# Expert rows of a mixture block: v rows two slots at once in 64x64 tiles, one ring of eleven buffers, a computed order for each block

## The chip, the cores and the metric

The kernel runs on one core of one Trainium2 chip. The metric is the device time of one execution in microseconds. A change of under 0.5% can't be told from none here.

## What is computed

The input is x, 1024 tokens of 1024 float32 numbers. The layer has two halves, and everything is float32.

```python
h = rmsnorm(x, pre_mix_g) * (1 + sc1) + sh1
q, k, v, qi, ki, wi, z, xbc, dt = split(h @ w_in)
attn = dsa_attention(rope(q), rope(k), v, rope(qi), rope(ki), wi)   # scores of an index pick the 256 best keys of a token
ssd = ssd_mixer(z, xbc, dt, ...)                                    # chunked state-space scan, chunks of 128
x = x + g1 * rmsnorm(concat(attn, ssd) @ w_out, post_mix_g)
h = rmsnorm(x, pre_ffn_g) * (1 + sc2) + sh2
# expert half, for blocks of 128 tokens
q = (h @ w_q).reshape(128, 8, 2, 64)
s = einsum('thid,hikd->thik', q, sub_keys)                          # 2 x 128 keys for each of 8 heads
sv, si = top_k(s, 16); fv, eidx = top 16 of the 16 x 16 sums, with their expert numbers
act = gelu(einsum('thkd,td->thk', u[eidx], h)) * softmax(fv)
x = x + g2 * rmsnorm(einsum('thk,thkd->td', act, v[eidx]), post_ffn_g)
```

So each token picks 8 x 16 = 128 experts, and for each it needs one row of u and one row of v (1024 float32, 4 KB each). A slot is one of the 128 places. For one slot of a block of 128 tokens, one indirect DMA gathers 128 rows (512 KB), a token to each partition. There are 8 x 128 slots, so 1024 gathers of u and 1024 of v.

## The kernel before

The program has three parts. First (0 to about 404 us) comes the projection: `w_in` is applied to all eight blocks of 128 tokens, and a part of the result is spilled to DRAM. Then comes the mixing of block 0 alone (attention, scan, `w_out`, choice of experts). Then follow eight block turns. In turn b the expert rows of block b are worked through, and the mixing of block b+1 is woven in between them. The last turn has no mixing. The mixing of block b attends to nb = b+1 blocks of keys, so it grows from turn to turn.

The roles in a turn are fixed, and each engine works its queue in order:

- GpSimd (POOL) issues every gather, L609 for u and L625 for v. A gather waits until the buffer that it fills is free.
- VectorE (DVE) takes each u row and forms its dot product with the token's vector (L1414). It does most of the mixing too, the search for 256 keys above all (32 pairs of `max` L1261 and `match_replace` L1264).
- ScalarE (ACT) applies gelu for 16 slots, and for each v slot it makes a diagonal 128x128 matrix of the slot's weights (`diag`, L806).
- TensorE (PE) adds a v slot into the sum `VB` (two PSUM banks): two float32 products of a 128x128 diagonal with 512 columns (L1047). Each float32 product is issued as two MATMUL records, so a slot has four.

u rows use a ring of six buffers (`UR = 6`), v rows one of four (`VR = 4`), diagonals one of four (`GR = 4`). A v slot can start only when the gelu of its group of 16 is done, so 75 v slots of a block (`LEFT`, kind "w") are carried into the next turn.

The order is the same on all engines. `plan` turns a table `PHASES` into a list of steps ("u", "w" or "v", slot, stage). The stage is a number on the scale of the mixing generators: each `yield` in them names a stage, and `weave.upto(stage)` runs the mixing up to it. The stages are 0 to 28 the convolution and the scan, 28 to 38 the index scores, 38 to 116 the search, 116 to 144 the eight attention heads, 144 to 162 `w_out` and the queries of the experts, and 162 to 207 the choice of experts. Six of the turns use the one list `LOOP`. In it the carried v slots mostly stand in the search ("(116, 8, 51, 0)": 8 u and 51 carried v).

The other users of PSUM: scores use two banks (`SB`), transposes two (`TB`), and `OB` and `XB` one each. When a sum is complete, `finish` (ACT L784, DVE L1382 to L1385) scales it in PSUM and adds it to x.

The issue of a v slot on TensorE is this:

```python
dg.wait(pe, b, n + 1 - back)                       # its diagonal
pe.wait_ge(v_in[r], ...)                           # its rows
for j in range(2):
    last = te.matmul(VB[:, j * 512:(j + 1) * 512], diag[n % GR],
                     v_ring[r][:, j * 512:(j + 1) * 512], start=(n == 0), stop=(n == SLOTS - 1))
```

## Time and profile before

| | |
|---|---|
| median of 3 runs | 3962.09 us (3955.24 to 3978.26) |
| profiled execution, its time | 3975.52 us |
| its span | 3973.9 us |
| granted TensorE clock, mean | 0.905 |
| PE busy | 3065.3 us (77%) |
| DVE busy | 2518.2 us (63%) |
| POOL busy | 2300.2 us (58%) |
| ACT busy | 848.5 us (21%) |
| moved by DMA | 1157.96 MB, mean 291 GB/s |

A line number is that of the kernel before. A group of instructions is given with its count, its busy time (overlaps counted once) and the mean of one, then the idle time of its engine just before it with what ended that. Matmuls overlap in their records, so a busy PE is not one at its peak. A turn begins when GpSimd copies the block's expert numbers (L600). The turns begin at 564, 857, 1281, 1705, 2136, 2566, 3008 and 3438 us.

### The profile page before, as it was taken

Reading aid. Unit: us, or ns where it says so; the run is one execution under the profiler, and the core shown is the slowest. Engines: PE = TensorE matmul, PEld = TensorE weight load, DVE = VectorE, ACT = ScalarE, POOL = GpSimd, SP = SyncE. Lnnn points to the kernel's source line nnn. Section 1 sums busy time; section 2 is a strip of 40 time slices with the busy share of each in tenths; the row PEclk is TensorE's granted clock in tenths of the full one; section 3 lists DMA queues with packets and bytes.
Section 4 is the critical chain, followed back from the end, with each engine's and each line's share of the span. In section 5 each row is a group of like instructions: output and inputs, shape, how many; then the busy total and the mean of one; then the engine's idle time right before and its main releaser. Section 6 shows DMA issues by size and latency. Waiting matters only on the chain.

```text
span 3973.9 us, 33726 instructions
## 1 busy us (share of the span) xinstructions
PE 3065.3 (77%) x9284; PEld 1487.2 (37%) x9284; DVE 2518.2 (63%) x5223; ACT 848.5 (21%) x1840; POOL 2300.2 (58%) x2125
## 2 busy tenths in 40 slices
PE   8999516868777877878787877787777878886767
PEld 5667412423243323433343334332443335332222
DVE  2423378785577657866777777877786887614441
ACT  1111202212222222121222222232212222111111
POOL 1000027765686657765776568655876477657774
PEclk9999657889889997999799988999899988999999
DMA  7421339988999889988998889988998799889997
GB/s 273 138 69 58 117 116 350 342 297 290 326 340 327 305 302 367 331 308 275 337 341 319 286 319 332 341 282 294 335 330 309 264 324 351 310 287 343 376 392 252
DMA packets 326537, 1157.96 MB, mean 291 GB/s; under 512 B 36805, under 2 KB 46021, under 8 KB 324297
## 3 DMA queue, kind: packets, MB, share of 16 engines
q0 software_dynamic: 296416, 1078.63, 76.1%
q1 hardware_dynamic: 29930, 77.18, 5.4%
q8 instruction: 73, 1.20, 0.1%
q14 instruction: 118, 0.97, 0.1%
HBM read 1140.98 MB, written 14.68 MB: 291 GB/s over the span
## 4 chain that ended last, share of the span: by engine, by line
PE 36%; DMA 27%; issue 15%; DVE 10%; POOL 7%; ACT 3%; POOLq 0%; ACTq 0%; SPq 0%; DVEq 0%
DMA ring<-in_peer_v,idxv 20%; PE ps L1047 19%; DMA ring<-in_peer_u,idxu 6%; PE ps L881 5%; POOL ring L609 4%; DVE ring L1414 4%; PE ps L889 3%; POOL ring L625 3%; PE ps L1014 2%; PE ps L1026 1%; PE ps L968 1%; PE ps L827 1%; PE ps L979 1%; PE ps L845 1%; PE ps L985 1%
## 5 line engine op out<-in xcount | busy, mean ns | idle before, releaser
L1047 PE MATMUL ps<-ring,diag 128*128 128x512 f32 x4096 | 2071.1, 645 | 718.0 <-DMA ring<-in_peer_v,idxv 551.7
L1414 DVE CUSTOM_DVE_ANT_0 ring<-ring,HX 128x1024 f32<-128x1024 f32 x1024 | 1245.7, 1223 | 893.8 <-DMA ring<-in_peer_u,idxu 884.4
L625 POOL DMA_INDIRECT ring<-in_peer_v,idxv x1024 | 1109.3, 1083 | 756.9 <-PE ps L1047 519.0
L1047 PEld LDWEIGHTS ps<-ring,diag 128*128 128x128 f32 x4096 | 764.3, 201 | 1886.5 <-issue 1276.6
L609 POOL DMA_INDIRECT ring<-in_peer_u,idxu x1024 | 1164.2, 1137 | 331.6 <-issue 275.3
L806 ACT ACTIVATE diag<-ident,wgt 128x128 f32<-128x128 f32 x1024 | 392.4, 398 | 1398.4 <-PE ps L1047 1374.0
L881 PE MATMUL ps<-W,ring 128*128 128x512 f32 (+4 forms) x640 | 206.7, 481 | 1.8 <-ACT ring L660 1.8
L600 POOL COPY idxu<-idxn 128x128 uint32<-128x128 uint32 x8 | 2.8, 355 | 308.3 <-DVE gn L1375 282.9
L1261 DVE MAX8 mx<-W 128x8 f32<-128x384 f32 (+5 forms) x192 | 171.6, 894 | 5.4
L1264 DVE MATCH_REPLACE8 W<-mx,W 128x384 f32<-128x384 f32 (+5 forms) x192 | 168.1, 876 | 0.0
L593 POOL DMA_DIRECT2D HX<-in_x x7 | 3.7, 531 | 256.9 <-DVE HX L1108 256.9
L881 PEld LDWEIGHTS ps<-W,ring 128*128 128x128 f32 x640 | 110.9, 192 | 98.4 <-issue 86.0
L827 PE MATMUL ps<-ident,W 128*128 128x128 f32 x288 | 60.3, 351 | 100.4 <-ACT W L748 100.0
L1026 PEld LDWEIGHTS ps<-W 128*128 128x128 f32 x1024 | 121.6, 197 | 13.1 <-issue 9.9
L1026 PE MATMUL ps<-W 128*128 128x128 f32 x1024 | 121.9, 281 | 2.2 <-ACT W L769 2.2
L1014 PE MATMUL ps<-W 128*128 128x512 f32 x256 | 119.8, 624 | 1.1 <-ACT W L758 1.1
L889 PEld LDWEIGHTS ps<-ring,W 128*128 128x128 f32 x1024 | 116.3, 193 | 2.5 <-issue 2.5
L889 PE MATMUL ps<-ring,W 128*128 128x128 f32 x1024 | 116.8, 277 | 0.0
L979 PE MATMUL ps<-KV,W 64*128 64x512 f32 (+3 forms) x192 | 94.6, 606 | 6.0 <-DVE W L1231 3.0
L827 PEld LDWEIGHTS ps<-ident,W 128*128 128x128 f32 x288 | 41.5, 176 | 139.2 <-ACT W L748 114.1
L985 PE MATMUL ps<-KV,W 128*128 128x64 f32 x576 | 89.0, 311 | 5.7 <-ACT W L755 5.7
L755 ACT COPY W<-ps 128x128 f32<-128x128 f32 (+7 forms) x64 | 40.9, 639 | 243.5 <-PE ps L985 233.3
(243 smaller groups left out, 2184.8 us busy)
## 6 DMA issues: line engine op xcount, KB each, us to landing
ring<-in_w_ada SPq DMA_DIRECT2D x32, 512.0 KB, 4.5
ring<-in_peer_u,idxu POOLq DMA_INDIRECT x1024, 6.2
ring<-in_peer_v,idxv POOLq DMA_INDIRECT x1024, 5.8
spill<-ring SPq DMA_DIRECT2D x8, 1280.0 KB, 4.5
ring<-in_w_ada SPq DMA_DIRECT2D x8, 1024.0 KB, 6.9
W<-spill SPq DMA_DIRECT2D x16, 512.0 KB, 5.7
W<-in_w_in SPq DMA_DIRECT2D x3, 2048.0 KB, 15.9
W<-in_w_in SPq DMA_DIRECT2D x1, 4128.0 KB, 24.8
```

What stands on the lines that cost most here:

```text
L609: pool.indirect_dma_start(out=u_ring[r], out_offset=None, in_=peer_u[0], in_offset=bass.IndirectOffsetOnAxis(ap=idxu[:, n:n + 1], axis=0), ...
L625: pool.indirect_dma_start(out=v_ring[r], out_offset=None, in_=peer_v[0], in_offset=bass.IndirectOffsetOnAxis(ap=idxv[:, n:n + 1], axis=0), ...
L806: sc.activation(diag[n % GR], ident, ACT.Copy, scale=wgt[:, n:n + 1]).then_inc(dg.sem, 1)
L827: last = te.transpose(dst[:, i * P:(i + 1) * P], src[:, i * P:(i + 1) * P], ident)
L881: last = te.matmul(bank(i)[:, at:at + width], hT[:, k, :], w_in_sb[:, k, col:col + width], start=(k == 0), stop=(k == KC - 1))
L889: last = te.matmul(bank(6 + t // 4)[:, t % 4 * P:(t % 4 + 1) * P], w_in_sb[:, k, C_XBC + t * P:C_XBC + (t + 1) * P], hT[:, k, :], start=(k ...
L1014: last = te.matmul(SB[:, j * 512:(j + 1) * 512], mixT[:, k, :], w_out_sb[:, k, j * 512:(j + 1) * 512], start=(k == 0), stop=(k == KC - 1))
L1026: last = te.matmul(SB[:, h * P:(h + 1) * P], w_q_sb[:, k, h * P:(h + 1) * P], h2T[:, k, :], start=(k == 0), stop=(k == KC - 1))
L1047: last = te.matmul(VB[:, j * 512:(j + 1) * 512], diag[n % GR], v_ring[r][:, j * 512:(j + 1) * 512], start=(n == 0), stop=(n == SLOTS - 1))
L1261: found = steps.count(ve.max(mx8, scores))
L1264: replaced = steps.count(ve.match_replace(scores, mx8, scores, TAKEN))
L1414: ve.tensor_tensor_reduce(u_ring[r], u_ring[r], h2c, 1.0, 0.0, ALU.mult, ALU.add, dots[:, n:n + 1]).then_inc(dot.sem, 1)
```

## The change

- **v slots in pairs.** TensorE is used as four tiles of 64x64. Tokens 0 to 63 (`TOP`) and 64 to 127 (`LOW_HALF`) of two slots are four independent products. They go to four places: the even slot's to its own half of the partitions, the odd slot's to the other half, one 64-row half to `VT` and the other to `VL` (two banks each). A diagonal is 64 columns wide (`ident2` is two 64x64 unit matrices one above the other), and there are eight of them. At the end `fold` (ACT) copies the crossed halves to SBUF, `add_halves` (DVE) adds them, and `scale_sum` does what `finish` did, from SBUF.
- **One ring.** u and v rows share eleven buffers, in the order of the plan over all turns. Gather g waits until the row of gather g-11 is used. The expert numbers are held twice.
- **A plan for each turn.** `plan(nb, carried, carry)` gives each section a share of the turn and spreads u rows and v pairs through it. Carried v slots are 42, 50, 56, 62, 66, 70 and 70. So the turns gather 214, 248, 250, 250, 252, 252, 256 and 326 rows (181, six times 256, and 331 before).
- **Mixing in four banks.** `SB` and `TB` stay, and the smaller users share them. The attention's transposed probabilities go through one bank, four blocks of keys at a time (`turns`). The order of a head on TensorE is now: wait for the exponentials, transpose, scores of the next head, second transpose, values.
- **DVE.** Scaling, masking and maximum of a head's scores are one instruction and a small negation. The causal mask is added to 128 columns only.
- Loops over blocks are written out.

```diff
-UR = 6
-VR = 4
-GR = 4
+RING = 11
+GR = 8
+PAIRS = SLOTS // 2
 SHORT = TOPK // P
-V_USED = SLOTS + 1
...
+ROW_US = 1.42
+DOT_US = 1.31
+CARRY = (0, 42, 50, 56, 62, 66, 70, 70, 0)
...
+def sections(nb):
+    if nb == 0:
+        return ()
+    wide = 0.16 + 0.133 * nb
+    index, select = (8.4 * wide, 64 * wide + 4) if nb > SHORT else (0.0, 0.5)
+    return ((8, 9, 9), (28, 11, 26), (38, index, 1.2 * index), (116, select, select),
+            (144, 8 * (wide + 0.2) + 2, 8 + 6 * nb), (162, 9, 48), (207, 58, 58))
...
+def plan(nb, carried, carry):
+    rows_u, rows_v = SLOTS, SLOTS + carried - carry
+    total = rows_u + rows_v
+    span = total * ROW_US
+    parts = sections(nb) or ((207, 0.0, span),)
+    low, high = 0.0, 50.0
+    for _ in range(50):
+        k = (low + high) / 2
+        low, high = (k, high) if sum(max(w, k * d) for _, d, w in parts) < span else (low, k)
+    walls = [max(w, low * d) for _, d, w in parts]
+    walls = [w * span / sum(walls) for w in walls]
+    room = list(walls)
+    steps, nu, nv = [], 0, 0
+    ready_at, gap_until, start, want_u, want_all = {}, 0, -1.0, 0.0, 0.0
+    carried_left = carried
+    for (end, _, _), wall, free in zip(parts, walls, room):
+        base_u, base_all = want_u, want_all
+        want_u += rows_u * free / sum(room) * (1 if nb else LEAD)
+        want_all += total * wall / span
+        want_all = max(want_all, min(want_u, rows_u))
+        first = nu + nv
+        last = end == parts[-1][0]
+        while nu + nv < (total if last else round(want_all)):
+            done = (nu + nv - first + 1) / max(want_all - first, 1)
+            at = len(steps)
+            can_u = nu < rows_u
+            if nv < carried_left:
+                can_v = True
+            else:
+                slot = nv - carried_left
+                can_v = nv < rows_v and at >= ready_at.get(slot // PK, END) and (slot or at >= gap_until)
+            behind = nu - (base_u + (want_u - base_u) * min(done, 1.0))
+            if can_v and (not can_u or behind >= 0):
+                back = nv < carried_left
+                slot = nv - carried_left + (SLOTS if back else 0)
+                nv += 2
+                if nv == carried_left:
+                    gap_until = len(steps) + FOLD_GAP
+                steps.append(["v", int(back), slot, 0.0])
+            elif can_u:
...
+    for what, later in (("fold", 1), ("add", 2), ("square", 3), ("scale", 5), ("commit", 14)):
+        at.setdefault(last + later, []).append((what, 0))
+    assert final or (29 <= steps[last][3] and steps[last + 14][3] < 143)
...
+def turns(nb):
+    return [(lo, min(lo + 4, nb)) for lo in range(0, nb, 4)]
+TURNS = tuple(HEADS * len(turns(b + 1)) for b in range(NB))
...
-        VB, SB, TB, OB, XB = bank(0, 2), bank(2, 2), bank(4, 2), bank(6), bank(7)
+        VT, VL, SB, TB = bank(0, 2), bank(2, 2), bank(4, 2), bank(6, 2)
+        XT, BT, CB, YD = bank(4), bank(5)[:, 0:256], bank(5)[:, 256:512], bank(6)
+        YO, SN, DT = bank(4), bank(5), bank(7)
+        PB, OB = bank(6), bank(7)
+        TOP, LOW_HALF = slice(0, P // 2), slice(P // 2, P)
...
+        PLANS = [plan(0 if b == NB - 1 else b + 2, CARRY[b], CARRY[b + 1]) for b in range(NB)]
+        ORDER, PLACE = [], {}
+        for b in range(NB):
+            for kind, back, n, _ in PLANS[b]:
+                for m in ((n,) if kind == "u" else (n, n + 1)):
+                    PLACE[kind, b - back, m] = len(ORDER)
+                    ORDER.append((kind, b - back, m))
+        def landed(kind, b, n):
+            g = PLACE[kind, b, n]
+            return row_in[g % RING], 16 * (g // RING + 1), rows[g % RING]
...
+            def room(g):
+                if g >= RING:
+                    kind, b, n = ORDER[g - RING]
+                    if kind == "u":
+                        dot.wait(pool, b, n + 1)
+                    else:
+                        vused.wait(pool, b, n // 2 + 1)
+                    pool.sem_inc(s_room, 1)
+            def gather(kind, b, n, table, index):
+                room(PLACE[kind, b, n])
+                sem, _, buf = landed(kind, b, n)
+                pool.indirect_dma_start(out=buf, out_offset=None, in_=table[0],
+                                        in_offset=bass.IndirectOffsetOnAxis(ap=index[:, n:n + 1], axis=0)).then_inc(sem, 16)
...
+                for kind, back, n, _ in PLANS[b]:
                     if kind == "u":
-                        r = n % UR
-                        if n >= UR:
-                            dot.wait(pool, b, n - UR + 1)
-                            pool.sem_inc(s_room, 1)
-                        pool.indirect_dma_start(
-                            out=u_ring[r], out_offset=None, in_=peer_u[0],
-                            in_offset=bass.IndirectOffsetOnAxis(ap=idxu[:, n:n + 1], axis=0),
-                        ).then_inc(u_in[r], 16)
+                        gather("u", b, n, peer_u, idxu[b % 2])
                     else:
-                        back = SLOTS if kind == "w" else 0
                         if n == 0:
-                            vused.wait(pool, b, 0)
-                            pool.sem_inc(s_room, 1)
-                            pool.tensor_copy(idxv, idxn).then_inc(idxc.sem, 1)
+                            vused.wait(pool, b - 1, 0)
+                            pool.tensor_copy(idxv[b % 2], idxn).then_inc(idxc.sem, 1)
                             idxc.wait(pool, b, 2)
                             pool.sem_inc(s_room, 1)
-                        r = n % VR
-                        if n >= VR:
-                            vused.wait(pool, b, n - VR + 1 - (V_USED if back else 0))
-                            pool.sem_inc(s_room, 1)
-                        pool.indirect_dma_start(
-                            out=v_ring[r], out_offset=None, in_=peer_v[0],
-                            in_offset=bass.IndirectOffsetOnAxis(ap=idxv[:, n:n + 1], axis=0),
-                        ).then_inc(v_in[r], 16)
-            experts(0, FIRST)
-            with pool.Fori(1, NB - 1) as b:
-                experts(b, LOOP)
-            experts(NB - 1, FINAL)
+                        gather("v", b - back, n, peer_v, idxv[(b - back) % 2])
+                        gather("v", b - back, n + 1, peer_v, idxv[(b - back) % 2])
...
-                for h in range(HEADS + 1):
-                    if h < HEADS:
-                        yield 118 + 3 * h
-                        smax.wait(act, b, h + 1)
-                        sc.activation(RL[h % 2][:, 0:nk], RL[h % 2][:, 0:nk], ACT.Exp, bias=negmax[:, h:h + 1],
-                                      accum_out=psums[:, h:h + 1]).then_inc(sexp.sem, 1)
-                    yield 119 + 3 * h
-                    if h < HEADS:
-                        ptps.wait(act, b, h + 1)
-                        if h:
-                            av.wait(act, b, h)
-                        sc.copy(PT.rearrange("p a n -> p (a n)")[:, 0:nk], TB[:, 0:nk]).then_inc(ptc.sem, 1)
...
+            def fold(b):
+                vused.wait(act, b, PAIRS)
+                sc.copy(fsum[TOP, :], VT[LOW_HALF, :])
+                sc.copy(fsum[LOW_HALF, :], VL[TOP, :]).then_inc(folded.sem, 1)
+            def square(b):
+                fadded.wait(act, b, 1)
+                sc.activation(h2n, fsum, ACT.Square, accum_out=stat[:, 3:4]).then_inc(frsum.sem, 1)
...
+                        if n >= GR or b - back:
+                            vused.wait(act, b - back, (n - GR) // 2 + 1)
+                        for m in (n, n + 1):
+                            sc.activation(diag[m % GR], ident2, ACT.Copy, scale=wgt[:, m:m + 1]).then_inc(dg.sem, 1)
...
+                def turn_probs(h, i):
+                    ptc.wait(pe, b, len(cuts) * h + i)
+                    lo, hi = cuts[i]
+                    turn(PB, RL[h % 2][:, lo * P:hi * P], hi - lo).then_inc(ptps.sem, 1)
...
                 scores(0)
                 for h in range(HEADS):
                     yield 118 + 3 * h
+                    sexp.wait(pe, b, h + 1)
+                    turn_probs(h, 0)
                     if h < HEADS - 1:
                         scores(h + 1)
-                    sexp.wait(pe, b, h + 1)
-                    if h:
-                        ptc.wait(pe, b, h)
-                    turn(TB, RL[h % 2], nb).then_inc(ptps.sem, 1)
-                    if h:
-                        yield 119 + 3 * h
-                        values(h - 1)
-                yield 142
-                values(HEADS - 1)
+                    if len(cuts) > 1:
+                        turn_probs(h, 1)
+                    yield 119 + 3 * h
+                    values(h)
...
+            def two_slots(b, n):
+                if n == 0:
+                    fadded.wait(pe, b, 0)
+                dg.wait(pe, b, n + 2)
+                bufs = []
+                for m in (n, n + 1):
+                    sem, value, buf = landed("v", b, m)
+                    pe.wait_ge(sem, value)
+                    bufs.append(buf)
+                for j in range(2):
+                    cols = slice(j * 512, (j + 1) * 512)
+                    for m, half, dst, outs in ((0, TOP, VT, TOP), (0, LOW_HALF, VL, LOW_HALF),
+                                               (1, TOP, VT, LOW_HALF), (1, LOW_HALF, VL, TOP)):
+                        last = te.matmul(dst[outs, cols], diag[(n + m) % GR][half, :], bufs[m][half, cols],
+                                         start=(n == 0), stop=(n == SLOTS - 2))
+                last.then_inc(vused.sem, 1)
...
-                    steps(ve.tensor_tensor(scores, scores, mask, ALU.add))
+                    steps(ve.tensor_tensor(scores[:, nk - P:nk], scores[:, nk - P:nk], causal, ALU.add))
...
-                    ve.scalar_tensor_tensor(out=RL[h % 2][:, 0:nk], in0=SB[:, 0:nk], scalar=HD ** -0.5, in1=unseen,
-                                            op0=ALU.mult, op1=ALU.add).then_inc(sread.sem, 1)
+                        ptps.wait(vec, b, len(turns(nb)) * (h - 1))
+                    ve.tensor_tensor_reduce(RL[h % 2][:, 0:nk], SB[:, 0:nk], unseen, HD ** -0.5, TAKEN,
+                                            ALU.add, ALU.max, rowmax[:, h:h + 1]).then_inc(sread.sem, 1)
...
-                    ve.tensor_reduce(negmax[:, h:h + 1], RL[h % 2][:, 0:nk], AX.X, ALU.max, negate=True)\
+                    ve.tensor_scalar(negmax[:, h:h + 1], rowmax[:, h:h + 1], -1.0, None, ALU.mult)\
...
+            def add_halves(b):
+                folded.wait(vec, b, 1)
+                ve.tensor_tensor(fsum[TOP, :], fsum[TOP, :], VT[TOP, :], ALU.add)
+                ve.tensor_tensor(fsum[LOW_HALF, :], fsum[LOW_HALF, :], VL[LOW_HALF, :], ALU.add).then_inc(fadded.sem, 1)
+            def scale_sum(b):
+                xcommit.wait(vec, b, 1)
+                frms.wait(vec, b, 1)
                 pert(ve.reciprocal(stat[:, 3:4], stat[:, 3:4]))
-                pert(ve.scalar_tensor_tensor(out=VB, in0=VB, scalar=stat[:, 3:4], in1=P2,
+                pert(ve.scalar_tensor_tensor(out=fsum, in0=fsum, scalar=stat[:, 3:4], in1=P2,
                                              op0=ALU.mult, op1=ALU.mult))
-                ve.tensor_tensor(x1c, x1c, VB, ALU.add).then_inc(xfin.sem, 1)
-            def experts(b, plan_steps, weave):
-                at = moments(plan_steps)
+                ve.tensor_tensor(x1c, x1c, fsum, ALU.add).then_inc(xfin.sem, 1)
```

## Rows read from the trace of the kernel before

**Rows 1.** The page: busy time, share of the span, instructions; and the chain that ended last
```profile
PE 3065.3 (77%) x9284; PEld 1487.2 (37%) x9284; DVE 2518.2 (63%) x5223; ACT 848.5 (21%) x1840; POOL 2300.2 (58%) x2125
PE 36%; DMA 27%; issue 15%; DVE 10%; POOL 7%; ACT 3%; POOLq 0%; ACTq 0%; SPq 0%; DVEq 0%
```

**Rows 2.** Busy time by stretch, turns 1, 6, 7; last: clock, DMA share, GB/s
```profile
857.00:1281.00 424.00, 329.11 (x870) 146.23 (x870) 288.27 (x663) 96.78 (x216) 284.69 (x259) 0.89 0.90 322
...
3008.00:3438.00 430.00, 351.67 (x1026) 165.03 (x1026) 346.15 (x660) 108.73 (x212) 287.57 (x259) 0.92 0.89 313
3438.00:3974.00 536.00, 396.61 (x821) 146.54 (x820) 164.38 (x271) 88.38 (x219) 341.78 (x332) 0.96 0.91 328
```

**Rows 3.** Groups of POOL in turns 1 to 6 (857 to 3438 us)
```profile
L609 POOL DMA_INDIRECT ring<-in_peer_u,idxu x768 | 885.5, 1153 | 249.9 <-issue 209.4 <-PE ps L1047 25.8 <-DVE dots L1414 10.6
L625 POOL DMA_INDIRECT ring<-in_peer_v,idxv x768 | 839.3, 1093 | 584.8 <-PE ps L1047 398.1 <-issue 163.1 <-DVE dots L1414 18.7
```

**Rows 4.** Who waited for whom in turn 6: us, times, longest
```profile
POOL ring L625 <- PE ps L1047: 69.4, 50, 4.8
DVE ring L1414 <- DMA ring<-in_peer_u,idxu: 65.8, 44, 11.4
```

**Rows 5.** L625: time from issue to landing, least, median, most
```profile
DMA to landing us min/median/max: 4.1/5.8/8.6
```

**Rows 6.** Groups of PE in turn 6: the v slots
```profile
L1047 PE MATMUL ps<-ring,diag 128*128 128x512 f32 x512 | 258.9, 647 | 63.5 <-DMA ring<-in_peer_v,idxv 41.3 <-ACT diag L806 21.7
```

**Rows 7.** PE in order of time, turn 6, index scores of 64 rows: start, us
```profile
3074.37 2.00 PE L968 MATMUL ps<-KV,W 64*128 64x512 f32 x8
3077.46 1.98 PE L968 MATMUL ps<-KV,W 64*128 64x512 f32 x4 [1.10 <-ACT W L742]
```

**Rows 8.** POOL in order of time, the boundary of turns 5 and 6
```profile
3007.94 0.29 POOL L600 COPY idxu<-idxn 128x128 uint32<-128x128 uint32 x1 [4.42 <-issue]
3009.06 0.97 POOL L609 DMA_INDIRECT ring<-in_peer_u,idxu  x1 [0.83 <-POOL idxu L600]
```

**Rows 9.** A dot product on DVE and a gather on POOL at one time
```profile
3013.57 1.23 DVE L1414 CUSTOM_DVE_ANT_0 ring<-ring,HX 128x1024 f32<-128x1024 f32 x1 [11.43 <-DMA ring<-in_peer_u,idxu]
3014.07 1.54 POOL L609 DMA_INDIRECT ring<-in_peer_u,idxu  x1 [0.30 <-issue]
```

**Rows 10.** Busy time by stretch and groups of POOL, 3600 to 3900 us
```profile
3700.00:3800.00 100.00, 69.45 (x136) 24.58 (x135) 46.97 (x79) 13.86 (x36) 76.60 (x71) 0.95 0.99 374
3800.00:3900.00 100.00, 72.28 (x150) 25.45 (x149) 46.03 (x77) 15.17 (x40) 72.56 (x73) 1.00 1.00 385
...
L609 POOL DMA_INDIRECT ring<-in_peer_u,idxu x112 | 119.1, 1063 | 35.2 <-issue 25.2 <-PE ps L1047 10.0
L625 POOL DMA_INDIRECT ring<-in_peer_v,idxv x102 | 107.2, 1051 | 39.7 <-issue 19.1 <-PE ps L1047 17.8 <-DVE dots L1414 2.1
```

**Rows 11.** Groups of DVE in turn 6
```profile
L1278 DVE SCALAR_TENSOR_TENSOR W<-ps,W 128x1024 f32<-128x1024 f32 x8 | 9.8, 1222 | 4.5 <-PE ps L979 4.4
L1282 DVE TENSOR_REDUCE negmax<-W 128x1 f32<-128x1024 f32 x8 | 9.7, 1216 | 0.0
```

**Rows 12.** PE in order of time, block 0's attention: two heads' scores
```profile
448.11 0.79 PE L979 MATMUL ps<-KV,W 64*128 64x128 f32 x2
...
449.71 0.58 PE L979 MATMUL ps<-KV,W 64*128 64x128 f32 x1
```

**Rows 13.** The end: last gather, last v slots, square, store
```profile
3957.84 0.95 POOL L625 DMA_INDIRECT ring<-in_peer_v,idxv  x1 [0.77 <-PE ps L1047]
...
3959.26 1.96 PE L1047 MATMUL ps<-ring,diag 128*128 128x512 f32 x4 [0.51 <-DMA ring<-in_peer_v,idxv]
...
3961.51 3.67 PE L1047 MATMUL ps<-ring,diag 128*128 128x512 f32 x8 [0.30 <-DMA ring<-in_peer_v,idxv]
...
3965.28 1.02 ACT L784 ACTIVATE W<-ps 128x1024 f32<-128x1024 f32 x1 [7.75 <-PE ps L1047]
...
3970.88 0.35 SPq L527 DMA_DIRECT2D out_x<-HX  x1
```

More of the change, by code:

```diff
@@ new lines, in plan @@
+def plan(nb, carried, carry):
[38 more added lines that the diff above has]
+            elif can_u:
+                if nu % PK == PK - 1:
+                    ready_at[nu // PK] = len(steps) + 5
+                steps.append(["u", 0, nu, 0.0])
+                nu += 1
+            else:
+                assert nv < rows_v
+                ready_at = {h: 0 for h in range(HEADS)}
+                gap_until = 0
+                continue
+            steps[-1][3] = start + (end - start) * min(done, 1.0)
+        start = float(end)
+    assert nu == rows_u and nv == rows_v
+    steps[-1][3] = 207.0
+    return [tuple(step) for step in steps]
@@ L125, in wait @@
         value = self.at(b, k)
-        if not (isinstance(value, int) and value == 0):
+        if value > 0:
             eng.wait_ge(self.sem, value)
@@ L436, in hybrid_block @@
         xout = sig("x_out", 16)
[L437 to L438 removed]
+        row_in = [sem(f"row_in{r}") for r in range(RING)]
         vstep = sem("vector_steps")
@@ L505, in _ @@
             late_loads(3, 0, 2)
-            with sp.Fori(4, NB - 1) as b:
+            for b in range(4, NB - 1):
                 store_staging(b)
@@ L539, in _ @@
             x_load(1)
-            with sp.Fori(1, NB - 1) as b:
+            for b in range(1, NB - 1):
                 xbc_load(b + 1)
@@ L695, in _ @@
                 project(b, True)
-            with act.Fori(4, NB - 1) as b:
+            for b in range(4, NB - 1):
                 project(b, True)
@@ L907, in _ @@
                 project(b, True)
-            with pe.Fori(4, NB - 1) as b:
+            for b in range(4, NB - 1):
                 project(b, True)
@@ L1053, in _ @@
             Weave(mixing(0, 1)).upto(END - 1)
-            experts(0, FIRST, Weave(mixing(1, 2)))
-            for b in range(1, NB - 1):
-                experts(b, LOOP, Weave(mixing(b + 1, b + 2)))
-            experts(NB - 1, FINAL, Weave(iter(())))
+            for b in range(NB - 1):
+                experts(b, Weave(mixing(b + 1, b + 2)))
+            experts(NB - 1, Weave(iter(())))
         @block.vector
@@ L1167, in _ @@
                 project(b, True)
-            with vec.Fori(4, NB - 1) as b:
+            for b in range(4, NB - 1):
                 ropes.begin()
```

289 lines of the change are left out of this document (138 added, 151 removed).

## The prediction

> **What bounds the kernel now.** I start with the page. No engine is near full: TensorE 77%, VectorE 63%, GpSimd 58%. The chain that ended last hops between TensorE (36%) and DMA (27%) [rows 1], so the engines hand one limit around. The next view is busy time by stretch. Turns 1 and 6 last 424 and 430 us, though VectorE's work in them is 288 and 346 us [rows 2]. So VectorE does not set them, and something common to all six does: their 256 gathers. A row costs 430 / 256 = 1.68 us.
>
> GpSimd issues them, so its groups come next. In turns 1 to 6 a gather takes 1.153 us (u) or 1.093 us (v), mean 1.12 [rows 3], and 0.30 us lie between two gathers that wait for nothing [rows 9]. Unhindered, a row would cost 1.42 us. GpSimd's idle time in these turns is 249.9 + 584.8 = 835 us, of which 1536 x 0.30 = 461 are those gaps. The other 374 us, 62 in each turn, are waits for a free buffer, nearly all for TensorE at L1047 and before v gathers (398.1 us with the gaps, [rows 3]; turn 6 alone 69.4 [rows 4]). On the other side of the ring VectorE waits 65.8 us in turn 6 for u rows that were issued late behind those v rows [rows 4].
>
> Why v buffers come free late can be worked out. A v row holds its buffer from issue to landing, 5.8 us [rows 5], then for its matmuls, 258.9 / 128 = 2.0 us [rows 6], and 0.3 us until the next issue: 8.1 us. Four buffers give one v row every 2.0 us at best, and TensorE itself needs 2.0 us for each, so where v rows are dense neither allows 1.42.
>
> **v slots in pairs.** Before, a slot is four MATMUL records on the whole array. Now each of four tiles gets four records for two slots. The trace has no 64-column tile, but it has 64-row ones: the index scores of one head take 1.98 us for four records, and those of two heads, one on rows 0 to 63 and one on 64 to 127, take 2.00 us for eight [rows 7]. So row halves run fully at one time, even where all four records of the first head stand ahead of the second head's. For column halves there is no row. The bounds are 2.0 us a pair (all four tiles at once) and eight records in a row, 8 x 0.43 + 0.2 = 3.6 us (only row halves at once; four records take 1.96 us and eight 3.67 [rows 13], so a step is 0.43 and a stream ends 1.96 - 4 x 0.43, about 0.2, later). Sixteen in a row, 7.0 us, is excluded by rows 7. I take 2.0: the tiles of two column halves share no output partition, and the nearest row shows tiles as independent. TensorE in turn 6 is then 64 x 2.0 = 128 us for v and 351.7 - 258.9 = 93 us for the rest, 221 of some 380. It is no longer in front.
>
> The Trainium skill, "TensorEngine Tiling (Array Packing)", section Key Properties, says that different tiles load weights and multiply in parallel; the trace agrees for row halves, and no row shows column halves. By it a pair costs the 2.0 us taken here.
>
> **One ring of eleven.** A v pair holds its first buffer 5.8 + 1.45 + 2.0 + 0.3 = 9.6 us, 6.6 rows at 1.45 us. A u row holds less. Eleven buffers leave 4.4 rows, 6.4 us, for an engine that comes late. So most of the 62 us a turn go. What is late next is GpSimd's own issue. It is not constant: the last gather, with VectorE idle, takes 0.95 us [rows 13], and one issued during a dot product 1.54 [rows 9]. The excess is 1.12 - 0.95 = 0.17 in turns 1 to 6. The same dots in a turn of 380 instead of 430 us meet more gathers: 0.17 x 430 / 380 = 0.20. Pace: 0.95 + 0.20 + 0.30 = 1.45 us. Bounds: 1.42 (no more excess) and 1.50.
>
> DMA allows this. Turn 1 moved 322 GB/s at a share of 0.90 [rows 2], 358 at full; a turn of 250 rows and 2.4 MB of other loads and stores is 133.5 MB, 373 us. From 3800 to 3900 us it moved 385 GB/s at 1.00 [rows 10], 347 us. My turns below are about 380.
>
> **The last turn.** From 3600 to 3900 us the v and u rows already alternate with no mixing: 112 + 102 gathers in 300 us, 1.40 each, DMA share 0.99 to 1.00 [rows 10]. The whole turn takes 536 us now, since its first stretch is carried v slots on four buffers. I take 326 x 1.40 = 456 us; bounds 1.36 and 1.45.
>
> **VectorE.** In turn 6: 346 us, less eight reductions of 1.22 (9.7), less two masks that shrink from 1.2, as any pass of that width, to about 0.3 (1.8), plus some 2 for the small operations and 2.5 for adding the halves: 339 us. It waits 430 - 346 - 66 = 18 us for other engines' mixing now [rows 2, 4, 11]. 357 us is under GpSimd's 256 x 1.45 + 5 = 376, but close; in turn 1 it is 300 against 365.
>
> **Attention heads.** The probabilities go through one bank in two parts, so a head has two rounds between TensorE and ScalarE, and the next head's scores now come after the first transposes. In the turns that lies beside gathers, inside the 6.4 us of slack. In block 0 it is bare: a head takes 449.71 - 448.11 = 1.60 us [rows 12] and I add 1.0 (0.79 for the scores no longer hidden, and a handover): 8 us in all, between 0 and 12. The memory cleared, the masks made and the loops written out lie under the projection or behind GpSimd's 58%: nothing.
>
> **Boundary and end.** GpSimd idles 4.4 us before it copies the expert numbers and 0.8 + 0.3 around the copy [rows 8], 5 more than a normal gap, seven times. It stays, as the copy still waits for the choice of experts. The end is 3973.9 - 3957.8 = 16 us after the last gather [rows 13]; two copies and two adds of about 1 us come into it: 20.
>
> **Sum, for the profiled execution.** Start 564 + 8 = 572. Turns 0 to 6 have 1722 gathers: x 1.45 = 2497. Boundaries 7 x 5 = 35. For stalls longer than the slack I leave 12 us a turn of the 62, 84 in all; that is a choice between 0 and 25. Last turn 456, end 20. Together 3664 us, 310 less than the span of 3974. The profiled execution took 3975.5 us, 13 more than the median of 3962, so the median forecast is about 3650.
>
> Own range: with 1.42, no stalls and 1.36 it is 572 + 2445 + 35 + 443 + 20 = 3515, less 13; with 1.50, 25 us a turn and 1.45 it is 572 + 2583 + 35 + 175 + 473 + 20 = 3858, less 13. All terms at one end together are unlikely: 3560 to 3740.
>
> **Rivals.**
>
> A, the forecast, 3650: 0.58. A0, as A with hardly a stall, 3550: 0.06. For it: in the last turn the pace of 1.40 is reached already with the small rings.
>
> B, VectorE becomes the bound in the late turns, 3740: 0.14. Each turn spreads its u rows evenly, so VectorE and the gathers wait for each other at 95% of load. If its 18 us of foreign waits become 40 to 50, turns 4 to 6 last 390 to 400 and the earlier ones 390: 90 more. Against it: turns 1 to 3 have 50 us and more of room.
>
> C, column halves do not run at once, 3810: 0.12. A pair costs 3.6 us, 1.8 a row. TensorE has 64 x 3.6 + 93 = 323 us in a turn, and in stretches of carried v rows (some 60 a turn) it sets 1.8 instead of 1.45: 21 us in each of seven turns, 147, and some more in the last. Nearly the same would come from another mechanism: if a record could not start before those ahead of it in the queue, each tile's second record would hold back the next tile's first, eight steps of 0.43 us a pair. Rows 7 speak against that one: the second head's four records would start with the first head's fourth, and the eight take 6 x 0.43 + 0.6 = 3.2 us; they took 2.00. So the chance is nearly all for the column halves. The Trainium skill, "TensorE: Matmul & The Clock Gate", Part 3, The mechanism, states that order (matmuls start and end in program order); here the trace differs, and by the rule a pair would be at least 3.4 us.
>
> D, slower, 4090: 0.06. One ring in strict order ties u rows to v rows. In the attention stage TensorE waits in its queue for ScalarE's exponentials and two copies of each head, with a v pair behind it. If that keeps a pair 15 us instead of under 6.4, about 9 us are lost in each of 8 heads of six turns, 430 us: 3650 + 440. It decides from 7 us lost a head. For it: one stalled row now blocks both kinds. Against it: today's longest wait of GpSimd for TensorE in turn 6 is 4.8 us [rows 4], with a tighter ring.
>
> E, no change, 3950: 0.04. DMA would be full at the share of 0.90. Against it: rows 10.
>
> **Range and chances.** A0, A, B and most of C are faster by over 0.5% (about what a measurement can tell from no change), together 0.90; E 0.04; D 0.06. The range takes in A0, A, B and C: 3535 to 3850.
>
> **What would show it.** In the profile after, a v pair's sixteen records take about 2.0 us when TensorE is not waiting (C: 3.6). GpSimd's busy share rises to about 65%, and its waits for TensorE in turns 1 to 6 fall from 424 us to under 100. Turns 1 to 6 last 370 to 395 us, the last 470 to 480. DMA moves 340 to 350 GB/s in them. VectorE's share in turn 6 passes 88%. The forecast fails if gathers get slower than 1.2 us each, or if GpSimd's waits move to VectorE's dots (B) or stay on TensorE (C, D).

## The result and the profile after

The median of four runs is 3855.3 us (3847.6 to 3859.0) against 3968.4 for the kernel before. The ratio is 0.9714, 95% interval 0.9679 to 0.975. The change makes the kernel faster by 2.9%, and the forecast of 3650 was for 8%. The measured time lies 5 us above the range given (3535 to 3850).

The page of the kernel after, in the lines that answer to [rows 1]:

```profile
PE 2490.6 (65%) x13380; PEld 1098.2 (29%) x13380; DVE 2458.9 (64%) x5304; ACT 735.9 (19%) x1871; POOL 2352.1 (61%) x2128
PE 34%; issue 17%; DVE 16%; DMA 15%; POOL 14%; ACT 4%; POOLq 0%; ACTq 0%; SPq 0%; DVEq 0%
```

TensorE lost 575 us of busy time, and only 121 us of span went with it. Busy time by stretch shows where. These are turns 1, 6 and 7 (columns as in [rows 2]):

```profile
918.00:1313.00 395.00, 240.02 (x1321) 91.08 (x1318) 283.66 (x673) 78.56 (x204) 297.22 (x251) 0.75 0.92 336
2965.00:3405.00 440.00, 283.50 (x1534) 116.24 (x1529) 331.85 (x672) 95.61 (x221) 289.29 (x258) 0.74 0.87 311
3405.00:3853.00 448.00, 262.89 (x1600) 72.28 (x1600) 172.40 (x282) 67.25 (x220) 322.09 (x328) 0.78 0.97 385
```

The last turn fell from 536 to 448 us (476 with the end were forecast) and moves 385 GB/s. Turn 1 fell from 424 to 395. Turn 6 did not fall at all (430, now 440), and turns 3 to 5 stand at 418, 422 and 422. Since no engine is full over a whole turn, the turn has to be cut into the sections of the mixing. First the kernel before, turn 6: the search for 256 keys, the eight heads, and `w_out`. The columns are length, then busy PE, PEld, DVE, ACT, POOL, then clock, DMA share and GB/s:

```profile
3095.00:3202.30 107.30, 92.44 (x203) 35.94 (x202) 91.50 (x115) 19.28 (x48) 56.66 (x58) 1.00 0.81 271
3202.30:3296.20 93.90, 66.89 (x258) 38.95 (x257) 78.42 (x120) 31.62 (x46) 74.00 (x59) 0.78 0.92 327
3296.20:3335.10 38.90, 33.38 (x68) 14.06 (x66) 30.80 (x51) 8.40 (x16) 30.37 (x29) 0.83 0.99 367
```

The same three sections of the kernel after:

```profile
3041.30:3167.60 126.30, 68.00 (x336) 17.31 (x328) 125.37 (x183) 11.01 (x38) 95.12 (x84) 0.63 0.94 338
3167.60:3248.80 81.20, 67.42 (x356) 37.72 (x360) 40.28 (x77) 34.09 (x64) 39.71 (x39) 0.77 0.75 257
3248.80:3286.20 37.40, 29.11 (x136) 10.52 (x128) 17.11 (x27) 7.55 (x18) 17.49 (x18) 0.91 0.68 238
```

In the search VectorE is busy 125.4 of 126.3 us. It had 8 dot products there by the old list and has 42 by the new plan. GpSimd is hardly less full: its gathers take 95.1 us, and 84 gaps of 0.304 us make it 120.7. In the heads and in `w_out` VectorE is busy 40 of 81 and 17 of 37 us, and GpSimd gathers too little for DMA (shares 0.75 and 0.68, where they were 0.92 and 0.99). The even order filled the section in which VectorE was nearly full, and left out those in which it had room.

Two more stretches belong to this picture, the search of turn 5 and the choice of experts in turn 6:

```profile
2615.30:2731.70 116.40, 62.85 (x283) 15.45 (x276) 110.40 (x173) 10.22 (x35) 94.90 (x71) 0.59 0.92 321
3318.90:3405.10 86.20, 45.99 (x236) 11.67 (x232) 83.11 (x288) 11.59 (x35) 64.54 (x52) 0.64 0.88 311
```

In turn 5 VectorE has 6 us to spare in the search, and GpSimd has none: 94.9 us of gathers and 71 gaps of 0.304 us are 116.5 of 116.4 us. A gather there takes 1.34 us on average, against 1.14 in turn 6. The choice of experts is a second section full of VectorE (83.1 of 86.2 us); before the change it lasted 73.1 us.

TensorE in order of time in turn 6 shows the pairs:

```profile
3013.07 3.62 PE L1134 MATMUL ps<-ring,diag 64*64 64x512 f32 x16 [3.00 <-DMA ring<-in_peer_v,idxv]
3016.62 1.98 PE L1045 MATMUL ps<-KV,W 64*128 64x512 f32 x4
3018.53 1.95 PE L1134 MATMUL ps<-ring,diag 64*64 64x512 f32 x16
```

Sixteen records take 1.95 us at the full granted clock (1.00 from 3018.5 to 3020.4 us), so the column halves do run at one time. The same sixteen take 3.62 us after a wait of 3 us, at a granted clock of 0.51: that is almost wholly the lower of the two clock levels (1.2 instead of 2.4 GHz). The mean granted clock of the run fell from 0.905 to 0.763.

GpSimd's groups in turns 1 to 6, to be read beside [rows 3]:

```profile
L677 POOL DMA_INDIRECT ring<-in_peer_u,idxu x769 | 911.7, 1186 | 460.7 <-issue 215.3 <-PE ps L1134 215.3 <-DVE dots L1511 24.7
L677 POOL DMA_INDIRECT ring<-in_peer_v,idxv x740 | 844.6, 1141 | 244.9 <-issue 212.8 <-DVE dots L1511 17.1 <-PE ps L1134 12.3
```

A gather takes 1.16 us on average. The waits of 1509 gathers are 460.7 + 244.9 - 1509 x 0.304 = 247 us, 41 a turn, where 62 were before and 12 were forecast. In the search of turn 6 they are 9 us, in the heads 29, most of them for TensorE. There GpSimd has run ahead by the eleven rows of the ring and waits until the mixing lets TensorE and VectorE reach the next row.

### The profile page after: what moved, and what is told of

Its sections match the earlier page's. It is cut to its first block, busy times and chain, and to the rows that moved or that the text cites. A ratio compares the mean times of both kernels' runs of the same rounds, so it can differ in the third digit from the quotient of the medians.

```text
span 3852.7 us, 39973 instructions
## 1 busy us (share of the span) xinstructions
PE 2490.6 (65%) x13380; PEld 1098.2 (29%) x13380; DVE 2458.9 (64%) x5304; ACT 735.9 (19%) x1871; POOL 2352.1 (61%) x2128
## 4 chain that ended last, share of the span: by engine, by line
PE 34%; issue 17%; DVE 16%; DMA 15%; POOL 14%; ACT 4%; POOLq 0%; ACTq 0%; SPq 0%; DVEq 0%
POOL ring L677 14%; PE ps L1134 11%; DMA ring<-in_peer_v,idxv 10%; DVE ring L1511 5%; DMA ring<-in_peer_u,idxu 5%; PE ps L957 5%; PE ps L965 3%; PE ps L1096 3%; PE ps L1108 3%; PE ps L903 2%; PE ps L1056 2%; PE ps L1070 2%; DVE W L1353 1%; DVE mx L1350 1%; PE ps L921 1%
## 5 line engine op out<-in xcount | busy, mean ns | idle before, releaser
L1134 PE MATMUL ps<-ring,diag 64*64 64x512 f32 x8192 | 1457.2, 847 | 1162.8 <-DMA ring<-in_peer_v,idxv 902.9
L1511 DVE CUSTOM_DVE_ANT_0 ring<-ring,HX 128x1024 f32<-128x1024 f32 x1024 | 1239.5, 1221 | 528.7 <-DMA ring<-in_peer_u,idxu 521.1
L677 POOL DMA_INDIRECT ring<-in_peer_u,idxu x1024 | 1190.5, 1163 | 552.2 <-issue 285.3
L677 POOL DMA_INDIRECT ring<-in_peer_v,idxv x1024 | 1134.6, 1108 | 352.2 <-issue 289.3
L1134 PEld LDWEIGHTS ps<-ring,diag 64*64 64x64 f32 x8192 | 380.2, 176 | 2144.4 <-issue 1703.5
L882 ACT ACTIVATE diag<-ident,wgt 128x64 f32<-128x64 f32 x1024 | 278.5, 337 | 571.7 <-PE ps L1134 561.6
L869 ACT ACTIVATE dots<-dots 128x16 f32<-128x16 f32 x64 | 13.8, 216 | 882.8 <-DVE dots L1511 882.6
L1369 DVE CUSTOM_DVE_ANT_0 W<-ps,W 128x128 f32<-128x128 f32 (+7 forms) x64 | 48.5, 757 | 193.4 <-PE ps L1056 193.3
L965 PEld LDWEIGHTS ps<-ring,W 128*128 128x128 f32 x1024 | 116.5, 194 | 2.5 <-issue 2.5
L903 PE MATMUL ps<-ident,W 128*128 128x128 f32 x288 | 63.5, 338 | 73.1 <-ACT W L815 70.2
L1070 PE MATMUL ps<-KV,W 128*128 128x64 f32 x576 | 98.8, 330 | 17.7 <-ACT W L822 17.7
L1056 PE MATMUL ps<-KV,W 64*128 64x512 f32 (+3 forms) x192 | 105.6, 670 | 6.3 <-DVE W L1322 6.3
```

Source lines behind the costliest of these rows:

```text
L677: pool.indirect_dma_start(out=buf, out_offset=None, in_=table[0], in_offset=bass.IndirectOffsetOnAxis(ap=index[:, n:n + 1], axis=0)).then_ ...
L882: sc.activation(diag[m % GR], ident2, ACT.Copy, scale=wgt[:, m:m + 1]).then_inc(dg.sem, 1)
L965: last = te.matmul(bank(6 + t // 4)[:, t % 4 * P:(t % 4 + 1) * P], w_in_sb[:, k, C_XBC + t * P:C_XBC + (t + 1) * P], hT[:, k, :], start=(k ...
L1056: last = te.matmul(SB[:, part], qT[half, h // 2, :], kT[half, part], start=True, stop=True)
L1070: last = te.matmul(OB[:, h * HD:(h + 1) * HD], PT[:, j, :], vv[:, j, h // 4 * HD:(h // 4 + 1) * HD], start=(j == 0), stop=(j == nb - 1))
L1134: last = te.matmul(dst[outs, cols], diag[(n + m) % GR][half, :], bufs[m][half, cols], start=(n == 0), stop=(n == SLOTS - 2))
```

## The experiments

Each kernel ran on a chip beside the kernel before, and the ratio to it is what is compared. Three theories stood at the outset: (1) the placing of rows, above all of u rows, against the sections; (2) TensorE's clock; (3) GpSimd's issue of a gather.

### u rows by VectorE's room (e1_room)

```diff
-    room = list(walls)
+    room = [max(w - d, 0.0) for w, (_, d, _) in zip(walls, parts)]
```

> Only the placing of u rows changes: a section gets u rows by the time that the plan leaves VectorE after its mixing (wall less mixing), not by its whole wall. Turn 6 then has 30 instead of 42 u rows in the search (56 instead of 42 v), and 60 instead of 37 in the heads and w_out. Theory 1 (the search is set by VectorE, which is 99% busy there, while the heads and w_out leave it idle): the search of turn 6 falls from 126 to about 112 us, turns 3 to 6 lose 8 to 15 us each, total 3800 to 3830. Theory 2 (TensorE's clock, which is granted half in many stretches, sets the time): no change within 15 us. Theory 3 (the issue of gathers by GpSimd, 1.17 us and 0.30): no change.

Measured: 3787 us, ratio 0.9514 (0.9474 to 0.9554), 2.0 points better than the change. Turn 6 falls from 440 to 410 us. Its three sections:

```profile
3003.30:3122.40 119.10, 62.62 (x416) 18.12 (x412) 117.64 (x164) 20.94 (x58) 90.59 (x84) 0.85 0.98 363
3122.40:3188.50 66.10, 56.00 (x296) 33.95 (x292) 46.58 (x89) 23.41 (x41) 45.31 (x38) 0.84 0.89 323
3188.50:3224.10 35.60, 20.46 (x72) 7.93 (x64) 26.34 (x44) 8.62 (x14) 25.76 (x21) 0.84 0.79 283
```

The search is 7 us shorter and still all VectorE; the heads are 15 us shorter, with v pairs taken out of them. The gain is larger than the forecast for it. Only an order of rows changed, so theory 1 holds for this part. Whether the heads gained by the pairs that left them or by the clock (0.84 for 0.77) was not parted.

### More rows in the heads and w_out as well (e2_walls)

```diff
-            (144, 8 * (wide + 0.2) + 2, 8 + 6 * nb), (162, 9, 48), (207, 58, 58))
+            (144, 8 * (wide + 0.2) + 2, 10 + 8 * nb), (162, 9, 62), (207, 58, 58))
-    room = list(walls)
+    room = [max(w - d, 0.0) for w, (_, d, _) in zip(walls, parts)]
```

> As e1_room, and the plan takes 10 + 8 nb for the heads and 62 for w_out and the queries, as the profile shows them, instead of 8 + 6 nb and 48, so more rows of both kinds stand there and fewer in the search and the choice. Theory 1: the turns come near the mean load, turn 6 from 440 to 400 us, total 3700 to 3780. Theory 2 and 3: within 20 us of the changed kernel, 3855.

Measured: 3712 us, ratio 0.9318 (0.9272 to 0.9365). That is inside theory 1's 3700 to 3780. Turns 1 to 6 now last 381, 391, 392, 390, 390 and 406 us. Turn 6's sections:

```profile
2928.50:3035.70 107.20, 63.52 (x468) 20.05 (x468) 105.50 (x142) 23.37 (x66) 70.96 (x73) 0.87 0.93 350
3035.70:3118.20 82.50, 70.95 (x260) 43.91 (x252) 59.71 (x112) 25.84 (x42) 61.69 (x51) 0.61 0.89 321
3118.20:3161.30 43.10, 19.80 (x56) 8.64 (x56) 34.37 (x60) 8.63 (x14) 35.17 (x27) 0.70 0.92 330
```

The heads take 82.5 us with 51 gathers begun, and took 81.2 with 38 in the kernel after. So 13 more rows there cost 1 us. The clock in them is lower (0.61 against 0.77), and TensorE has fewer records (260 against 356) and is busy 71 of the 82.5 us. So this run doesn't show that the clock costs nothing there. Of the 34 us that turn 6 gained, 19 lie in the search and 14 in the choice of experts, which now has fewer dots as well:

```profile
3190.40:3262.20 71.80, 44.17 (x320) 13.29 (x320) 65.11 (x255) 14.74 (x46) 52.06 (x47) 0.89 0.93 352
```

### Zeros to keep TensorE busy (e4_warm)

```diff
+                if n:
+                    for half, dst, outs in ((TOP, VT, TOP), (LOW_HALF, VL, LOW_HALF),
+                                            (TOP, VT, LOW_HALF), (LOW_HALF, VL, TOP)):
+                        zero = ident[half, HP:P] if half is TOP else ident[half, 0:HP]
+                        te.matmul(dst[outs, 0:512], zero, P2[half, 0:512], start=False, stop=False)
                 dg.wait(pe, b, n + 2)
```

> Ahead of each v pair's waits TensorE multiplies zeros for half a pair's length (eight records in four tiles, about 1.0 us at the full clock), added into the open sum, so that it idles less. Theory 2 (clock): the granted clock rises from 0.76 to 0.85 or more, the pairs in waiting stretches take 2 instead of 3.6 us, total 3780 or less. Theory 1: the clock rises but the turns stay, 3850 to 3880, as TensorE has room outside the heads; there the dummies cost up to 8 us a turn.

Measured: the clock rose to 0.847, and the time to 3888 us, ratio 0.9764 (0.973 to 0.9797). The search of turn 6:

```profile
3069.00:3195.30 126.30, 73.60 (x492) 23.01 (x484) 125.37 (x185) 10.81 (x37) 92.94 (x83) 0.84 0.94 338
```

At a clock of 0.84 instead of 0.63 it lasts the same 126.3 us, with VectorE at the same 125.4. Theory 2 falls as the cause of the missing gain there. The dummies take time of their own, so this run does not say what the lower clock costs in the heads.

### The pairing undone (e5_single)

```diff
-                for j in range(2):
-                    cols = slice(j * 512, (j + 1) * 512)
-                    for m, half, dst, outs in ((0, TOP, VT, TOP), (0, LOW_HALF, VL, LOW_HALF),
-                                               (1, TOP, VT, LOW_HALF), (1, LOW_HALF, VL, TOP)):
-                        last = te.matmul(dst[outs, cols], diag[(n + m) % GR][half, :], bufs[m][half, cols],
+                for m in range(2):
+                    for j in range(2):
+                        cols = slice(j * 512, (j + 1) * 512)
+                        last = te.matmul(VT[:, cols], diag[(n + m) % GR], bufs[m][:, cols],
```

(The fold is one copy, and the diagonals are four of 128 columns.)

> The pairing is undone: each v slot is again two products of a 128x128 diagonal, in the new order, ring and plan (two slots are still released together; four diagonals). Theory 1: pairing matters where TensorE is the bound, in the heads (9 to 18 pairs by 2 us: 20 to 30 us a turn) and hardly in the search: 3950 to 4050. Theory 2: since single slots keep the clock up, two slots take 4.0 instead of 2.0 to 3.6 us and little is lost: 3855 to 3920. If the ring and the order alone were what gained: 3855.

Measured: 4041 us, ratio 1.0149 (1.010 to 1.0197). So the new order and ring with single slots are slower than the kernel before, and undoing the pairing costs 4.4 points, some 175 us. The price is that of the whole edit: the diagonals are also four instead of eight, and two slots still give up their buffers together. TensorE's v slots in turn 6, beside [rows 6]:

```profile
L1128 PE MATMUL ps<-ring,diag 128*128 128x512 f32 x513 | 267.2, 673 | 91.1 <-DMA ring<-in_peer_v,idxv 69.9 <-ACT diag L877 21.2
```

In turn 6 its search lasts the same 126.2 us again, and the heads 89 and `w_out` 45 instead of 81 and 37. In this turn the pairing gains outside the search, which is full of VectorE's work.

### Still fewer u rows in the search (e6_search)

```diff
-    room = [max(w - d, 0.0) for w, (_, d, _) in zip(walls, parts)]
+    room = [max(w - d, 0.0) * (0.4 if end == 116 else 1.0) for w, (end, d, _) in zip(walls, parts)]
```

> As e2_walls, with the search's share of u rows cut to 0.4 of it: turn 6 has 10 u and 64 v rows in the search instead of 19 and 56, and the heads and w_out get them. If VectorE sets the search (mixing about 82 us, 1.25 for each dot), turn 6's search falls from 107 to 95 to 98 us and the total to 3660 to 3690. If the limit has moved to GpSimd's issue or to the heads, where VectorE then has 46 dots beside its mixing, what the search gives is lost there: 3700 to 3720.

Measured: 3706 us, ratio 0.931 (0.9262 to 0.9357), the same as e2_walls. The search of turn 6 fell to 99 us, `w_out` grew to 47:

```profile
2932.70:3031.80 99.10, 65.20 (x508) 20.42 (x504) 97.05 (x123) 23.20 (x67) 67.52 (x71) 0.91 0.96 365
3031.80:3111.00 79.20, 66.22 (x268) 40.94 (x260) 63.07 (x119) 26.73 (x42) 61.09 (x49) 0.65 0.94 341
3111.00:3157.80 46.80, 17.52 (x40) 8.21 (x40) 37.45 (x62) 6.86 (x11) 38.34 (x28) 0.68 0.86 295
```

What the search gave was taken elsewhere: the whole no longer answers to u rows moved out of the search.

### Eight buffers instead of eleven (e7_ring8)

```diff
-RING = 11
+RING = 8
```

(With the plan of e2_walls; the memory of eleven stays set aside.)

> As e2_walls, with eight of the eleven buffers used. The forecast's working gave a v pair 9.6 us of hold, 6.6 rows at 1.45, and 4.4 buffers of slack. With eight the slack is 1.4 rows, 2 us: waits of gathers for buffers come back, 3900 or more. If engines seldom come late by more than 2 us, 3710 to 3740.

Measured: 3931 us, ratio 0.9886 (0.9835 to 0.9937), 5.7 points above e2_walls, and the last turn goes from 448 to 506 us. GpSimd in turns 1 to 6:

```profile
L677 POOL DMA_INDIRECT ring<-in_peer_u,idxu x769 | 876.5, 1140 | 382.4 <-issue 217.8 <-PE ps L1134 115.2 <-DVE dots L1511 44.8
L677 POOL DMA_INDIRECT ring<-in_peer_v,idxv x740 | 829.5, 1121 | 381.9 <-issue 209.1 <-PE ps L1134 142.7 <-DVE dots L1511 27.4
```

Waits for TensorE rise from 117 to 258 us (e2_walls: 61.7 + 55.4). So the last three buffers are worth 5.7 points with this plan, more than the placing of rows (4.0), as the working of the hold time led one to expect.

### The order of a head (e8_order, e3_order)

```diff
                 for h in range(HEADS):
                     yield 118 + 3 * h
+                    if h < HEADS - 1:
+                        scores(h + 1)
                     sexp.wait(pe, b, h + 1)
                     turn_probs(h, 0)
-                    if h < HEADS - 1:
-                        scores(h + 1)
```

> As e2_walls, with the next head's scores ahead of the wait for the exponentials, as in the kernel before. If the order of a head costs time in the heads (turn 6 there 83 us), they fall by 1 us or more a head, 8 to 15 us a turn, total 3620 to 3660. If TensorE's own work and the rows in between set the heads, 3700 to 3720.

> The changed kernel with the next head's scores ahead of the wait for the exponentials, as in the kernel before, nothing else. If the order of a head costs in the heads (67 to 81 us in turns 3 to 6), the total falls by 20 to 50 us; after e8_order's 13 us under e2_walls I expect 3830 to 3850.

Measured: with the plan of e2_walls 3699 us, ratio 0.931 (0.9264 to 0.9356); alone on the changed kernel 3895 us, ratio 0.9772 (0.9739 to 0.9806) against the change's 0.9714. Neither is a gain that can be told, and the second may be a small loss. The expectation of 3620 to 3660 was wrong, as the heads stay at 83 us in turn 6, and so was that of 3830 to 3850 for the second.

### A sum of the row instead of a dot product (e9_onein)

```diff
-                        ve.tensor_tensor_reduce(buf, buf, h2c, 1.0, 0.0, ALU.mult, ALU.add,
-                                                dots[:, n:n + 1]).then_inc(dot.sem, 1)
+                        ve.tensor_reduce(dots[:, n:n + 1], buf, AX.X, ALU.add).then_inc(dot.sem, 1)
```

> The changed kernel with each u row's dot product left out: VectorE sums the row instead, an instruction of about the same length that reads one operand instead of two (the output is not the layer's). If a gather that GpSimd issues during a dot is slowed by the two operands that VectorE reads, the mean gather of turns 1 to 6 falls from 1.16 us to about 1.0 and the time by up to 0.1 us for each gather where the issue is the limit, 3780 to 3830. If the slowing comes from full DMA queues, gathers stay at 1.16 and the time at 3855.

Measured: 3713 us, ratio 0.9342 (0.9295 to 0.9388), though the instruction takes 1.212 us where the dot took 1.221. GpSimd in turns 1 to 6:

```profile
L677 POOL DMA_INDIRECT ring<-in_peer_u,idxu x768 | 757.7, 987 | 568.5 <-PE ps L1134 266.5 <-issue 198.4 <-DVE dots L1511 100.0
L677 POOL DMA_INDIRECT ring<-in_peer_v,idxv x742 | 725.6, 978 | 276.4 <-issue 202.4 <-DVE dots L1511 49.2 <-PE ps L1134 22.9
```

A gather falls from 1.16 to 0.98 us with the same gathers in the same order. The DMA queues are no emptier: their share in turns 1 to 6 is 0.91 after 0.90, and they move 341 GB/s after 325. So what slows a gather is the dot product beside it. The reduction differs from the dot in three ways: it reads no second operand, writes no row, and is another kind of instruction. The trace of the kernel after parts them:

```profile
3062.87 1.21 DVE L1511 CUSTOM_DVE_ANT_0 ring<-ring,HX 128x1024 f32<-128x1024 f32 x1
3062.97 1.93 POOL L677 DMA_INDIRECT ring<-in_peer_u,idxu  x1 [0.30 <-issue]
...
3135.72 1.20 DVE L1353 MATCH_REPLACE8 W<-mx,W 128x1024 f32<-128x1024 f32 x1
3136.53 0.95 POOL L677 DMA_INDIRECT ring<-in_peer_u,idxu  x1 [1.21 <-PE ps L1134]
...
3187.01 1.23 DVE L1369 CUSTOM_DVE_ANT_0 W<-ps,W 128x1024 f32<-128x1024 f32 x1 [6.97 <-PE ps L1056]
3187.76 0.94 POOL L677 DMA_INDIRECT ring<-in_peer_u,idxu  x1 [0.30 <-issue]
```

The first gather begins inside a dot (L1511) and ends 0.82 us after the dot does. The second begins inside a `match_replace`, which writes a row as long as the dot's, and isn't slowed. The third begins inside the attention's scaling (L1369), the same kind of instruction as the dot, with a row written and two rows read. One of the two is in PSUM, and the gather isn't slowed. Over the whole trace the 821 gathers begun inside a dot take 1.35 us on average, the 70 inside that `match_replace` at most 0.954, the 26 inside L1369 at most 0.947, and the 632 with VectorE idle 0.945. So neither the write nor the kind of instruction is what slows a gather; what is left is the second operand, where both are read from SBUF.

The early turns gain most (turn 1 from 395 to 364 us) and turn 6 hardly (440 to 435), where VectorE alone nearly fills the search. In the search of turn 5 GpSimd was the full engine, and now VectorE is, 6.5 us earlier:

```profile
2493.40:2603.30 109.90, 54.97 (x304) 14.76 (x296) 109.03 (x135) 10.22 (x35) 70.58 (x75) 0.75 0.97 356
```

So theory 3 is true beside theory 1, and in the search the two are one thing: the dots fill VectorE and lengthen the gathers.

### Both together (e10_both)

```diff
+    room = [max(w - d, 0.0) * (0.6 if end == 116 else 1.0) for w, (end, d, _) in zip(walls, parts)]
```

(With the sections of e2_walls and the order of e8_order.)

> e8_order and a milder form of e6_search together (the search's share of u rows times 0.6). Theory 1 has the turns of e8_order and e6_search at 372 to 411 us and 382 to 405 us, with the search no longer full of VectorE: 3680 to 3700. If GpSimd's issue at 1.45 to 1.50 us a row is what now sets the turns, nothing is left to win: 3690 to 3710.

Measured: 3707 us, ratio 0.9308 (0.9274 to 0.9342). The four versions e2_walls, e6_search, e8_order and e10_both can't be told apart. All are 4 points better than the change as made. The time lies in the range expected if nothing was left to win (3690 to 3710), and above that of theory 1 (3680 to 3700).

## Why the forecast was wrong

The terms of the sum, for the profiled execution (3664 forecast, 3852.7 measured; the pace of turn 0 is taken as that of turns 1 to 6):

| term | forecast us | measured us |
|---|---|---|
| start to the first copy of expert numbers | 572 | 571 |
| turns 0 to 6: 1722 gathers at the issue pace | 2497 (1.45) | 2528 (1.164 + 0.304 = 1.468) |
| turns 0 to 6: boundaries and stalls | 119 | 306 |
| last turn and end | 476 | 448 |

**The stalls are the step that failed.** "For stalls longer than the slack I leave 12 us a turn" became (306 - 35) / 7 = 39. It stood on the paragraph on VectorE, which compared VectorE's work of a whole turn, 357 us, with GpSimd's 376. The work is not the mistake: VectorE's busy time in turn 6 was forecast at 339 and is 332. But all engines follow one written order, and a section in which one engine is full can't lend its lack to the next. The search of turn 6 holds 82 us of VectorE's mixing, and 42 dots fill it to 126 us for 84 rows, 1.50 a row. (In that dense row a dot adds 1.03 us, as the record of one overlaps that of its neighbour.) The heads and `w_out` then have 56 rows for 119 us, 2.1 a row. Both counts were to be had from the plan printed in the diff. In the search of turn 5 the full engine was GpSimd, with gathers of 1.34 us. The forecast spread the slowing by dots evenly too, as 0.20 us on every gather. Rival B named the mechanism (VectorE in the late turns at evenly spread u rows), at 3740 and 0.14, and it too took the turn as a whole. Moving rows alone (e1_room, e2_walls) brought 4 points back, 142 us of it in turns 0 to 6. Of the 306 us of boundaries and stalls 187 are left there, and the rest of the gain is a shorter gather (1.151 for 1.164 us).

**The pace of gathers** was right in kind and a little low: 1.164 us for 1.15. The working rounds up on the way, as 0.17 x 430 / 380 is 0.19 and not 0.20. e9_onein shows that the excess comes from the dots.

**Pairs.** 2.0 us was right for a busy TensorE (1.95), and C falls: the four tiles run at one time. The forecast left out the clock. TensorE waits more than before, its mean granted clock fell from 0.905 to 0.763, and a pair at the lower level takes 3.6 us; v records in turn 6 are 181 us busy instead of the forecast 128. e4_warm shows that this is not what sets the search. What it costs in the heads stays open. The Trainium skill, "TensorEngine Tiling (Array Packing)", section Key Properties, says that different tiles load weights and multiply in parallel; the trace agrees, for column halves too. The Trainium skill, "TensorE: Matmul & The Clock Gate", Part 3, The mechanism, says that matmuls start in program order; by the estimate in the forecast a pair would then take at least 3.4 us at the full clock, and the trace shows 1.95.

**Ring.** Eleven buffers were needed, and e7_ring8 bears out the hold time. GpSimd's waits for TensorE in turns 1 to 6 fell from 424 us to 228, not to "under 100"; with rows placed better they are 117. The forecast would have read waits that stay on TensorE as a sign of C or D. C is out, as a pair takes 1.95 us. D's mechanism is there in small: before the heads of turn 6 TensorE stands 10.7 us waiting for ScalarE's exponentials, with a v pair behind it, and GpSimd then waits 5.7 us for that pair's buffer. Over these heads GpSimd waits 23.5 us for TensorE (with the gaps), 3 us a head where D had 9. Moving rows halved the sum.

**Heads in block 0.** Their period went from 1.60 us to 2.31 (0.7 more for 1.0 forecast):

```profile
448.83 0.79 PE L1056 MATMUL ps<-KV,W 64*128 64x128 f32 x2
...
451.14 0.79 PE L1056 MATMUL ps<-KV,W 64*128 64x128 f32 x2
```

**The last turn** came out 28 us better, 448 us with its end for 326 rows. Rivals A0, D and E fall with the result: the gain was neither larger nor absent, nor was there a loss, and DMA moved up to 409 GB/s.

**The other signs** mostly failed with the stalls: GpSimd's busy share is 61% (65% forecast), VectorE's in turn 6 is 75% (over 88%), DMA moves 336 and 311 GB/s in turns 1 and 6 (340 to 350), and only turns 1 and 2 (395 and 389 us) lie near or within 370 to 395.

Still open: with rows well placed, turns 0 to 6 take 2692 us, 187 more than the issue pace of that run (1.455 us a row), 35 of them at the boundaries. No experiment names the rest. Nor was the better placing run together with gathers that no dot slows.

## What to carry to other kernels

When several engines follow one written order, add up each engine's work for each section, not for the whole loop: the loop takes at least the sum over sections of the largest, not the largest of the sums. An even spread of independent work suits only an engine that is idle everywhere. Before a faster unit is credited, list who is second in each section, since a section gains only up to that.

## What the runs showed of the hardware

- Four 64x64 tiles of TensorE, with float32 operands and two tiles writing other partitions of the same PSUM banks, run at one time: sixteen records in 1.95 us, as long as four on the whole array (1.96, [rows 13]).
- This change took load off TensorE, and its mean granted clock fell from 0.905 to 0.763. Sixteen records took 3.62 us at a granted clock of 0.51 and 1.95 us at 1.00.
- A gather issued by GpSimd takes 0.945 us with VectorE idle, and 1.35 on average when it begins inside a dot product, which reads two operands from SBUF; it then ends 0.82 us after the dot (median). One that begins inside a `max` or `match_replace` of the search, or inside the attention's scaling with one of its two operands in PSUM, takes at most 0.954 us. With the dots exchanged for reductions of the same length the mean of turns 1 to 6 falls from 1.16 to 0.98 us, worth 3.7 points of the whole.
